# Six PSUM banks and 448-column matmuls for the down tiles of a product-key expert layer

### Which function is being tuned?

```python
def _peer(x, wq, sub_keys, down, up):
    ...
    s = jnp.einsum('thcd,hcnd->thcn', qry, sub_keys).astype(jnp.float32)
    s1, i1 = lax.top_k(s[:, :, 0], PEER_TOPK)
    s2, i2 = lax.top_k(s[:, :, 1], PEER_TOPK)
    ...
    gate = jax.nn.softmax(top_s, axis=-1)
    ...
        a = jax.nn.gelu(jnp.einsum('ted,td->te', down[eb], tb).astype(jnp.float32), approximate=False)
        return jnp.einsum('te,ted->td', (a * gb).astype(up.dtype), up[eb])
```

### What does the change do?

Down tiles 36 to 121 (`WIDE`, empty before) take the high products as one matmul of 448 columns; ScalarE copies one half of the result out, VectorE adds the other, and `Gelu` then runs on the sum in `H`, three tiles later. From tile 32 on the down tiles rotate over six banks instead of two. The gathers and their products are spread evenly from tile 42 to 119; the gathers of the up rows start at up tile 8. Up tiles 118 and 119 are done chunk by chunk together, psS's chunks first, and the folds and the low parts of the last eight tiles are put in another order.

```diff
-WIDE = []
-APART_AT = [42 + 2 * k for k in range(SPAN)] + [74 + 3 * k for k in range(SPAN)]
+WIDE = list(range(36, 122))
+APART_AT = [42 + 77 * q // (APART - 1) for q in range(APART)]
-RAISE_AT = [62 + 7 * q // 4 for q in range(APART)]
+RAISE_AT = [8 + 5 * q for q in range(10)] + [58 + 57 * q // 21 for q in range(APART - 10)]
+FOLD_ORDER = (2, 3, 4, 5, 0, 1, 6, 7)
+ROTATE = 32
+GELU_LAG, SUM_LAG = 3, 2
+def down_bank(j):
+    return j % 2 if j < ROTATE else (j - ROTATE) % 6
+def gelu_order():
+    out = []
+    for j in range(E_TILES):
+        if j - GELU_LAG in WIDE:
+            out.append(j - GELU_LAG)
+        if j not in WIDE:
+            out.append(j)
+    return out
+GELUS = gelu_order()
+H_COUNT = [max(GELUS.index(i) for i in range(j + 1)) + 1 for j in range(E_TILES)]
...
-        if j + 4 < E_TILES - 4:
+        if j + 4 < FOLDED + 2:
             out.append(("act", j + 4))
+        if j in (FOLDED - DEPTH, FOLDED - DEPTH + 1):
+            first = FOLDED + 2 * (j - FOLDED + DEPTH)
+            out += [("late", first), ("late", first + 1)]
         if j == FOLDED - 1:
-            out += [("fold", c) for c in range(KD)]
+            out += [("fold", c) for c in FOLD_ORDER] + [("act", FOLDED + 2), ("act", FOLDED + 3)]
+            out += [("late", m) for m in range(FOLDED + 4, E_TILES - 1)]
...
                 if what == "down":
                     act.wait_ge(tile_used, DOWN + j + 1)
+                    src = chunk_bank(down_bank(j))
                     if j in WIDE:
-                        act.activation(H[:, j, 0:SD], psG[j % 2][:, S:S + SD], ACT.Copy).then_inc(h_low, 1)
-                    if j - 1 in WIDE:
-                        act.wait_ge(h_sum, WIDE.index(j - 1) + 1)
-                        act.activation(H[:, j - 1, 0:SD], H[:, j - 1, 0:SD], ACT.Gelu).then_inc(h_out, 1)
+                        act.activation(H[:, j, :], src[:, S:S + SD], ACT.Copy).then_inc(h_low, 1)
+                    if j - GELU_LAG in WIDE:
+                        act.wait_ge(h_sum, WIDE.index(j - GELU_LAG) + 1)
+                        act.activation(H[:, j - GELU_LAG, :], H[:, j - GELU_LAG, :], ACT.Gelu).then_inc(h_out, 1)
...
             def apply_gates(g):
                 if g % GROUPS == 0:
-                    dve.wait_ge(h_out, (half + 1) * HALF)
+                    dve.wait_ge(h_out, H_COUNT[(half + 1) * HALF - 1])
...
             def add_low(j):
                 dve.wait_ge(h_low, WIDE.index(j) + 1)
-                dve.tensor_tensor(H[:, j, 0:SD], psG[j % 2][:, 0:SD], H[:, j, 0:SD], ALU.add).then_inc(h_sum, 1)
+                dve.tensor_tensor(H[:, j, :], chunk_bank(down_bank(j))[:, 0:SD], H[:, j, :], ALU.add).then_inc(h_sum, 1)
...
                 if what == "down":
-                    if j - 1 in WIDE:
-                        add_low(j - 1)
                     rest(DOWN + j + 3)
+                    if j - SUM_LAG in WIDE:
+                        add_low(j - SUM_LAG)
...
                     if j in WIDE:
-                        pe.matmul(psG[j % 2][:].rearrange("p (b n) -> p b n", b=2)[:, :, 0:SD], wh[:, k, :],
+                        pe.matmul(out.rearrange("p (b n) -> p b n", b=2)[:, :, 0:SD], wh[:, k, :],
                                   b_two[:, :, k, 0:SD], start=k == 0, stop=False)
-                        mm = pe.matmul(psG[j % 2][:, S:S + SD], wl[:, k, :], b_hi[:, k, 0:SD], start=False,
-                                       stop=k == KD - 1)
+                        mm = pe.matmul(out[:, S:S + SD], wl[:, k, :], b_hi[:, k, 0:SD], start=False, stop=k == KD - 1)
...
+            def up(tiles):
+                for j in tiles:
+                    lo_wait(UP + j)
+                    pe.wait_ge(act_lo, j + 1)
+                for c in range(KD) if len(tiles) == 1 else FOLD_ORDER:
+                    if tiles[0] == 0 and c < WIDE_CHUNKS:
+                        bank_free(DOWN_LAST[c])
+                    for j in tiles:
+                        up_chunk(j, c)
...
+                elif what == "up" and j == FOLDED - 1:
+                    up((j - 1, j))
```

More of the change, by code:

```diff
@@ L256 @@
 FOLDED = E_TILES - LAST
+FOLD_ORDER = (2, 3, 4, 5, 0, 1, 6, 7)
[10 more added lines that the diff above has]
+            out.append(j)
+    assert sorted(out) == list(range(E_TILES))
+    return out
+GELUS = gelu_order()
+H_COUNT = [max(GELUS.index(i) for i in range(j + 1)) + 1 for j in range(E_TILES)]
+DOWN_BEFORE = [max((i for i in range(j) if down_bank(i) == down_bank(j)), default=None) for j in range(E_TILES)]
+DOWN_LAST = [max(i for i in range(E_TILES) if down_bank(i) == b) for b in range(6)]
 DECODE_AT = [22, 24] + [32 + 2 * k for k in range(DECODE - 2)]
@@ L363 @@
 TABLE_ORDER = table_order()
-def late_tiles(j):
-    first = E_TILES - LAST + 2 * (j + DEPTH - (E_TILES - LAST))
-    return range(max(first, E_TILES - LAST), min(first + 2, E_TILES - 1))
 class Steps:
@@ L471, in build @@
         of_token = sb("of_token", [P, 3 * SPAN])
-        raised_x = [sb(f"raised_x{i}", [P, D], at=R_at + (36 + 4 * i) * 1024) for i in range(SETS)]
+        raised_x = [sb(f"raised_x{i}", [P, D], at=at) for i, at in enumerate((B_at + 8192 + 4 * SD * 4, R_at + 36 * 1024))]
         turned_x = sb("turned_x", [P, KD, SD], at=R_at + 48 * 1024)
@@ L631, in chunk_bank @@
         def chunk_bank(c):
-            return (psS[:, 0:512], psS[:, 512:1024], psT[:, 0:512], psT[:, 512:1024], psG[0][:], psG[1][:],
+            return (psG[0][:], psG[1][:], psS[:, 0:512], psS[:, 512:1024], psT[:, 0:512], psT[:, 512:1024],
                     psO[:, 0:S], psO[:, S:2 * S])[c]
@@ L984, in _ @@
                     act.wait_ge(tile_used, DOWN + j + 1)
+                    src = chunk_bank(down_bank(j))
                     if j in WIDE:
-                        act.activation(H[:, j, 0:SD], psG[j % 2][:, S:S + SD], ACT.Copy).then_inc(h_low, 1)
-                    if j - 1 in WIDE:
-                        act.wait_ge(h_sum, WIDE.index(j - 1) + 1)
-                        act.activation(H[:, j - 1, 0:SD], H[:, j - 1, 0:SD], ACT.Gelu).then_inc(h_out, 1)
+                        act.activation(H[:, j, :], src[:, S:S + SD], ACT.Copy).then_inc(h_low, 1)
+                    if j - GELU_LAG in WIDE:
+                        act.wait_ge(h_sum, WIDE.index(j - GELU_LAG) + 1)
+                        act.activation(H[:, j - GELU_LAG, :], H[:, j - GELU_LAG, :], ACT.Gelu).then_inc(h_out, 1)
                     if j not in WIDE:
-                        act.activation(H[:, j, 0:SD], psG[j % 2][:, 0:SD], ACT.Gelu).then_inc(h_out, 1)
+                        act.activation(H[:, j, :], src[:, 0:SD], ACT.Gelu).then_inc(h_out, 1)
                     split(DOWN + j + DEPTH)
@@ L1000, in _ @@
                 elif what == "fold" and j < WIDE_CHUNKS:
-                    if j == 0:
+                    if j == FOLD_ORDER[0]:
                         act.wait_ge(act_lo, TURNED_H)
-                    act.wait_ge(chunk_done, j + 1)
+                    act.wait_ge(chunk_done, FOLD_ORDER.index(j) + 1)
                     act.activation(turned_x[:, j, :], chunk_bank(j)[:, SD:2 * SD], ACT.Copy).then_inc(fold_low, 1)
@@ L1030, in _ @@
                     split(UP + j + DEPTH)
-                elif what == "up":
-                    for late in late_tiles(j):
-                        split(UP + late)
                 elif what == "late":
@@ L1519, in fold @@
             def fold(c):
-                dve.wait_ge(fold_low, c + 1)
+                dve.wait_ge(fold_low, FOLD_ORDER.index(c) + 1)
                 dve.tensor_tensor(turned_x[:, c, :], chunk_bank(c)[:, 0:SD], turned_x[:, c, :], ALU.add).then_inc(folded, 1)
@@ L1538, in _ @@
                         rest(UP + j + 3)
-                    if j + DEPTH >= E_TILES - LAST:
-                        for late in late_tiles(j):
-                            rest(UP + late)
                 elif what == "late":
@@ L1911, in _, with bank_free @@
                             mm.then_inc(turn_done, 1)
+            def bank_free(j):
+                if j is None:
+                    return
+                if j in WIDE:
+                    pe.wait_ge(h_sum, WIDE.index(j) + 1)
+                else:
+                    pe.wait_ge(h_out, GELUS.index(j) + 1)
             def down(j):
@@ L1915, in down @@
                 lo_wait(n)
[L1916 to L1919, removed]
+                bank_free(DOWN_BEFORE[j])
+                if j == ROTATE:
+                    pe.wait_ge(score_out, PH * NT)
+                out = chunk_bank(down_bank(j))
                 wh = hi[hi_slot(n)][:].rearrange("p (k c) -> p k c", c=P)
@@ L1923, in down @@
                     if j in WIDE:
-                        pe.matmul(psG[j % 2][:].rearrange("p (b n) -> p b n", b=2)[:, :, 0:SD], wh[:, k, :],
+                        pe.matmul(out.rearrange("p (b n) -> p b n", b=2)[:, :, 0:SD], wh[:, k, :],
                                   b_two[:, :, k, 0:SD], start=k == 0, stop=False)
```

(24 more changed lines are left out.)

### What does the profiler show before the change?

The page is one execution under the profiler, slowest core; times in us unless marked ns, Lnnn a source line. Parts: engine busy times, 40 slices in busy tenths (PEclk is TensorE's granted clock), DMA queues, the critical chain, the costliest instruction groups (busy, mean ns, idle before and its releaser), DMA issues.

```text
span 1036.0 us, 20304 instructions
## 1 busy us (share of the span) xinstructions
PE 1009.8 (97%) x8228; PEld 949.7 (92%) x8228; DVE 799.9 (77%) x1380; ACT 534.9 (52%) x883; POOL 233.4 (23%) x231
## 2 busy tenths in 40 slices
PE   9999999999999999989999999999999999999967
PEld 8987888898799999989999999999999999999954
DVE  5667766846679999767999889677777878787764
ACT  5554545454365455566655555544444445554450
POOL 3000000100068894622222211010010122223200
PEclk9999999999999999999999999999999999999989
DMA  9943334642446567888888887677777788998931
GB/s 323 383 158 102 103 102 160 234 138 82 150 135 202 191 206 218 286 313 285 286 283 290 285 263 267 220 230 232 228 227 233 227 314 312 302 335 307 336 126 41
DMA packets 67261, 236.05 MB, mean 228 GB/s; under 512 B 9184, under 2 KB 9744, under 8 KB 66784
## 3 DMA queue, kind: packets, MB, share of 16 engines
q1 hardware_dynamic: 49536, 178.28, 51.7%
q0 software_dynamic: 17056, 55.94, 15.9%
q10 hardware_dynamic: 576, 0.52, 0.2%
HBM read 224.72 MB, written 8.39 MB: 225 GB/s over the span
## 4 chain that ended last, share of the span: by engine, by line
PE 89%; DMA 6%; DVE 2%; ACT 1%; issue 1%; SPq 0%; ACTq 0%
PE psG L1589 16%; PE psG L1591 15%; PE psG L1590 15%; PE psS L1990 5%; PE psG L1990 4%; PE psT L1990 4%; DMA raw<-in_up 3%; PE psO L1591 3%; PE psO L1589 3%; PE psO L1590 3%; PE psS L1991 2%; PE psG L1991 2%; PE psT L1991 2%; DMA raw<-in_down 2%; PE psO L1946 1%; PE psO L1947 1%
## 5 line engine op out<-in xcount | busy, mean ns | idle before, releaser
L797 ACT ACTIVATE hi<-raw 128x1024 fp32r<-128x1024 f32 x325 | 343.6, 1059 | 316.0 <-DMA raw<-in_up 168.0
L1049 DVE TENSOR_TENSOR lo<-raw,hi 128x1024 fp32r<-128x1024 f32 x291 | 353.5, 1219 | 81.0 <-ACT hi L797 80.2
L1589 PE MATMUL psG<-b_two,hi 128*128 128x224 f32 (+1 forms) x1088 | 302.9, 278 | 4.3 <-ACT H L991 3.9
L1591 PE MATMUL psG<-b_two,lo 128*128 128x224 f32 (+1 forms) x1088 | 299.1, 275 | 0.0
L1590 PE MATMUL psG<-b_two,hi 128*128 128x224 f32 (+1 forms) x1088 | 299.1, 275 | 0.0
L1589 PEld LDWEIGHTS psG<-b_two,hi 128*128 128x128 f32 x1088 | 208.7, 192 | 6.7 <-issue 3.8
L1590 PEld LDWEIGHTS psG<-b_two,hi 128*128 128x128 f32 x1088 | 208.8, 192 | 0.1
L1591 PEld LDWEIGHTS psG<-b_two,lo 128*128 128x128 f32 x1088 | 208.8, 192 | 0.0
L727 POOL TENSOR_TENSOR lo<-raw,hi 128x1024 fp32r<-128x1024 f32 x34 | 82.3, 2432 | 102.6 <-ACT hi L797 102.3
L1567 DVE TENSOR_TENSOR act_two<-H,act_two 128x224 fp32r<-128x224 f32 x128 | 49.2, 387 | 67.4 <-ACT act_two L1028 67.0
L1990 PE MATMUL psS<-act_two,hi 128*128 128x448 f32 x240 | 85.7, 387 | 2.2 <-DVE lo L1049 1.7
(11 more groups left out here) (367 smaller groups left out, 2050.0 us busy)
## 6 DMA issues: line engine op xcount, KB each, us to landing
raw<-in_down SPq DMA_DIRECT2D x128, 512.0 KB, 4.5
raw<-in_up SPq DMA_DIRECT2D x128, 512.0 KB, 4.5
raw<-in_w_stream SPq DMA_DIRECT2D x73, 512.0 KB, 3.8
one_kept<-one POOLq DMA_DIRECT2D x28, 256.0 KB, 4.6
one<-one_kept POOLq DMA_DIRECT2D x28, 256.0 KB, 4.3
w<-in_w SPq DMA_DIRECT2D x4, 512.0 KB, 12.4
xT<-in_xT SPq DMA_DIRECT2D x4, 256.0 KB, 5.6
memT<-in_memT SPq DMA_DIRECT2D x1, 1024.0 KB, 7.2
```

Of the source, the lines that this page charges most:

```text
L797: act.activation(hi[hi_slot(n)][:], raw[slot(n)][:], ACT.Copy).then_inc(hi_done, 1)
L1049: dve.tensor_tensor(lo[slot(n)][:], raw[slot(n)][:], hi[hi_slot(n)][:].bitcast(FP32), ALU.subtract)\
L1589: pe.matmul(out, hi_l, hi_r, start=start, stop=False)
L1591: return pe.matmul(out, lo_l, hi_r, start=False, stop=stop)
```

### How long did it take before?

| | |
|---|---|
| time, median of 3 runs | 1040.15 us (1039.81 to 1043.39) |
| the profiled execution: time, span | 1037.82 us, 1036.0 us |
| busy: PE, PEld, DVE, ACT, POOL | 1009.8, 949.7, 799.9, 534.9, 233.4 us |
| `rest`, lo 128x1024 on VectorE, mean | 1219 ns; 55 of them from 490 to 650 us |
| `product`, 128x1024 on VectorE, mean | 1217 ns; 19 of them from 490 to 650 us |
| low part of act_two, 128x224 on VectorE, mean | 387 ns |
| `Gelu` of a down tile, 128x224 on ScalarE, mean | 347 ns |
| down matmuls in 390:410, 430:450 and 450:470 us | 181, 156 and 174 |
| PE busy in 890:910, 930:950 and 970:990 us | 19.48, 19.78 and 19.07 us of 20 |
| 48 matmuls of `last` for psS, from 997.48 us on | 12.79 us in the chain of waits |
| 24 matmuls of `last` for psT, from 1022.20 us on | 5.60 us in the chain of waits |
| granted clock, 990:1010 and 1010:1036 us | 0.83 and 0.91 |

### What did the forecast say?

The prediction took TensorE as the bound where the change acts, with VectorE becoming it beside the gates. Its terms, -4 + 7 - 2.5 - 1.5 - 8 = -9 us, gave 1031 us, range 1017 to 1042 us.

### Did it help?

Change in run time: -1.3%.

The kernel after takes 1026.37 us, median of 4 runs (1024.71 to 1028.95), beside 1039.98 us for the kernel before in the same comparison (1036.91 to 1043.39). The ratio is 0.9871 with a 95% interval of 0.9833 to 0.9908: faster by about 13.4 us. The profiled execution of after took 1028.95 us and its span is 1026.8 us, so the two profiles differ by 9.2 us only: the profiled execution of after is the slowest of its four. The change touches nothing ahead of the first down tile, and there after lost 1.9 us (tile 0 is taken from its bank at 298.24 us before and at 300.12 us after); from tile 0 on it gained 11.0 us.

What follows compares the result with a forecast made beforehand.

Steps and rivals of the forecast that it cites:

- first and third term: Wide tiles ahead of the gates, 4 us less; even gathers around 430 to 470 us, about 2.5 us less.
- The end: End of the kernel: the 7.0 us wait for the folds nearly goes and the clock partly recovers, 8 us less for both.
- another reason: At the end: two tiles' chunks are folded while TensorE still multiplies, so the 7.0 us wait for folds should nearly go.
- Beside the gates: Gate stretch: VectorE becomes the bound, 168 us against 152 us of TensorE over 55 tiles; about 7 us more.
- the waits between engines that it named: Gate stretch: some waits between the engines, counted within the about 7 us more expected there.
- Ahead of the gates: Before the gate groups: 28 wide tiles keep their gain, 4 us; even gathers return about 2.5 us around 430 to 470 us.
- The 2.5 us: Around 430 to 470 us: even gathers give back most of 31 lost matmul slots of 0.11 us, about 2.5 us.
- The up stage: Late in the up stage: even gathers give back 1.5 us.

### Why was the prediction right in its time but not in all of its terms?

The forecast was 1031 us, 9 us less than before, and 1026.4 us was measured. Its terms were: 4 us less by wide down tiles ahead of the gate groups; 7 us more beside the gate groups (tiles 63 to 121), where VectorE would become the bound; 2.5 us less by even gathers around 430 to 470 us; 1.5 us less in the up stage; 8 us less at the end. In the two profiles the same stretches gave 3.2 us less for the first and third term together, nothing for the second, 0.4 and 7.9 us less for the last two. That the sum came near is in part luck: the 7 us that did not come stand against 4.4 us of forecast gains that did not come either.

**The main cause of the gain is the last 46 us and the up stage ahead of them, not the 86 wide tiles.** From the last down tile to the end of the span the kernel before took 372.0 us and the kernel after 363.8 us, 8.2 of the 11.0 us that the profiles show from the first down tile on. The four kernels that have both the new end and the even gathers took 362.2 to 363.8 us there, whatever their down tiles; with the old end and even gathers it was 369.0 us, with the new end and the old gathers 366.5 and 368.7 us. So the new order of the end is worth about 5 to 7 us and the even gathers 3 to 6 us, together 8 to 10, each figure from single executions. As whole kernels: with only the end put back, 3.6 us of gain were left of 13.4; with only the gathers put back 8.2; with the wide tiles taken out 10.2; with only the 28 wide tiles ahead of the gates, 13.6; and the new end alone gave 4.9. The three losses by removal (9.8, 5.2 and 3.2 us) add to more than 13.4 us; with intervals of 2 to 4 us on each side, whether the parts help one another beyond what the cuts show stays open.

**The end (forecast 8 us, measured 7.9): right in size, the reason only in part.** Before, TensorE stood for 7.0 us because VectorE came late to the folds. Its timeline there, without its small `act_two` operations:

```profile
986.39 2.35 DVE L1049 TENSOR_TENSOR lo<-raw,hi_last 128x1024 fp32r<-128x1024 f32 x2
988.66 1.28 DVE L1515 SCALAR_TENSOR_TENSOR raised_x<-rows,coefs,raised_x 128x1024 f32<-128x1024 f32 x1
...
990.16 2.35 DVE L1049 TENSOR_TENSOR lo<-raw,hi_last 128x1024 fp32r<-128x1024 f32 x2
...
992.74 2.35 DVE L1049 TENSOR_TENSOR lo<-raw,hi 128x1024 fp32r<-128x1024 f32 x2
...
995.31 1.22 DVE L1049 TENSOR_TENSOR lo<-raw,hi 128x1024 fp32r<-128x1024 f32 x1
...
996.75 0.68 DVE L1521 TENSOR_TENSOR turned_x<-psS,turned_x 128x224 f32<-128x224 f32 x2
```

These are seven low parts of late tiles and a raised row ahead of the first fold (`turned_x`). The chain of waits of the kernel after (start, duration, what) has four low parts there, and `last` starts 0.5 us after the start of the last folded matmul (988.9 us):

```profile
983.91 2.27 DVE lo L1071 x2
986.18 0.30 DVE act_two L1586
986.48 2.27 DVE lo L1071 x2
988.76 0.61 DVE turned_x L1543 x2
989.41 5.86 PE psS L1997 x24
995.33 5.81 PE psS L1997 x24
```

By distances between starts the 6.8 us are made up of three low parts and three `act_two` operations that now come behind the folds (3.4 + 0.9 us), one raised row that the even gathers put elsewhere (1.2 us), and 1.3 us by which VectorE reached the first late low part sooner, measured against the last folded matmul; before, it had stood idle for 2.76 us, until 983.51 us, behind ScalarE and a transfer of 8.15 us, while after, its last such idle time ended at 973.94 us. With only the end put back as before, the wait was 4.9 us.

The forecast gave another reason: that two tiles are multiplied chunk by chunk together, so that the first chunks can be folded while TensorE still multiplies. The folds never waited for these chunks. The last folded matmul into psS ended at 988.53 us before and at 985.35 us after, and the first fold started at 996.75 and 988.67 us, without idle time of VectorE in front of it. What was missing was VectorE's time, not early chunks; no kernel with the new order and without the pairing was run.

The 48 matmuls behind the pause also got faster, 5.86 + 5.81 = 11.67 us instead of 12.79 us. The granted clock shows why. The windows of before, the pause and then those 48 matmuls:

```profile
990.00:997.48 7.48, 0.46 (x5) 0.27 (x4) 7.48 (x12) 6.21 (x17) 0.00 (x0) 0.74 0.36 133
997.48:1010.26 12.78, 12.78 (x50) 10.36 (x51) 3.48 (x9) 2.51 (x4) 0.00 (x0) 0.88 0.00 0
```

and those of after over the same matmuls:

```profile
989.40:995.30 5.90, 5.86 (x24) 4.44 (x25) 5.67 (x11) 5.63 (x12) 0.00 (x0) 1.00 0.52 178
995.30:1001.10 5.80, 5.77 (x26) 4.74 (x27) 1.92 (x4) 1.67 (x2) 0.00 (x0) 1.00 0.01 3
```

Before, the granted clock was 0.50, the 1.2 GHz level, from 994 us, in the pause, to 1000 us, and full from 1002 us on, 0.88 on average over the 48 matmuls; without the pause it was full throughout. With the end put back the pause, the 0.88 and 12.78 us for these matmuls were back. So 6.8 us come from the wait and 1.1 us from the clock.

**Beside the gates (forecast 7 us more, measured no difference): the mechanism right, the term mis-sized.** VectorE did become the bound, as was forecast: with additions in the gate stretch VectorE is busy for 158 of 160 us and TensorE idle for 8; with the wide form ahead of the gates only, VectorE has 17.5 us to spare, and the stretch takes the same (172.4 and 171.5 us); with the addition cut to 32 columns the stretch is 5.3 us shorter. What failed is the price of an instruction in a full queue. The forecast took 0.39 us for an addition and 1.22 us for a product, their mean durations. The timeline of VectorE of the kernel after shows the price from start to start:

```profile
601.91 1.22 DVE L1071 TENSOR_TENSOR lo<-raw,hi 128x1024 fp32r<-128x1024 f32 x1
603.05 0.38 DVE L1506 TENSOR_TENSOR H<-psT,H 128x224 f32<-128x224 f32 x1
603.35 0.68 DVE L1501 TENSOR_TENSOR H<-psO,H 128x512 f32<-128x512 f32 x1
603.95 1.22 DVE L1071 TENSOR_TENSOR lo<-raw,hi 128x1024 fp32r<-128x1024 f32 x1
605.08 0.38 DVE L1506 TENSOR_TENSOR H<-psG,H 128x224 f32<-128x224 f32 x1
605.38 1.21 DVE L1512 TENSOR_TENSOR rows<-rows,x_apart 128x1024 f32<-128x1024 f32 x1
606.51 0.68 DVE L1488 TENSOR_TENSOR one<-iota,i2T 128x1024 f16<-128x1024 f16 x1
607.12 0.42 DVE L1489 TENSOR_TENSOR same<-iota,i1T 128x512 f16<-128x512 f16 x1
607.57 0.69 DVE L1491 TENSOR_TENSOR one<-same,g_two 128x1024 f16<-128x1024 f16 x1
608.17 1.22 DVE L1071 TENSOR_TENSOR lo<-raw,hi 128x1024 fp32r<-128x1024 f32 x1
```

Each starts about 0.08 us before the end of the one ahead. A low part costs 1.14, an addition 0.30, a product 1.13, a gate group 0.60 + 0.61 + 0.45 + 0.60 = 2.26 us. With a gate group every 17/8 tiles and 23 products in 58 tiles a tile needs 1.14 + 0.30 + 1.06 + 0.45 = 2.95 us; measured were 171.48 / 58 = 2.96. Before, TensorE set the pace with 2.68 us of a tile and 0.50 us of a gate group (16 matmuls) every 17/8 tiles, 2.92 us, and the stretch gave 2.96 us as well. The equality is a coincidence of the two sums. The forecast's extra work was 55 x 0.39 + 4 x 1.22 = 26 us on top of 142; by starts, and with the 21 products that fell there instead of 23, it is 55 x 0.30 + 2 x 1.13 = 19 us, which makes 161 us, beside 160 before. The forecast's 168 us was already 8 above 160, so its 7 us held nothing for the waits between engines that it named, and none was needed: VectorE, as the bound, was idle for 2 of 160 us.

The Trainium skill ("Perfetto Trace Analysis", section "Optimizing Scalar/DVE Operations") says that a part of the fixed time in a profiled VectorE instruction overlaps with the next instruction; the trace agrees, by the 0.08 us above. The Trainium skill (the same page, section "Identifying the Most-Contended Engine") takes the busy share as a fair measure for VectorE but not for matmuls; here too, PE shows 97% in both kernels, while VectorE's share and the weight loads' tell the change of bound.

**Ahead of the gates (forecast 4 and 2.5 us, measured 3.2 together): the first term right, the second not.** A wide tile takes 2.50 us instead of 2.68, more than the 0.15 us counted on, and over the stretch the five kernels with wide tiles took 74.8 to 79.6 us, the three with narrow ones 79.4 to 80.6. The 2.5 us did not come: with even gathers, six banks and narrow tiles, tiles 35 to 63 took 80.5 us, beside 79.4 before. The slots lost around 430 to 470 us were filled there (182 matmuls in 430:450 and 182 in 450:470 us, beside 156 and 174: 32 lost before, where the forecast has 31), but 34 others were lost from 410 to 430 us, behind a transfer of 7.55 us. The forecast gave that recovery to the gathers alone. But before, TensorE waited 3.0 us between 430 and 476 us for ScalarE to empty one of two banks, and 3.4 us with only the new end put in; with six banks this wait was gone, with the old gathers too, though there 3.1 us of waits for low parts stood in its place. The step that failed is the cause of the lost slots: they were lost to the wait for one of two banks, and the six banks end it. The stretch has 3.4 us of spread with one and the same code.

**The up stage (forecast 1.5 us, measured 0.4 in the two profiles): right as to sign.** With the old gathers put back into the whole change the stage took 4.1 us longer, with the rest unchanged; beside the kernel before, the stage took 0.3 to 2.1 us less in the kernels with even gathers. With the old gathers the DMA engines were busy for 0.90 of the time from 860 to 960 us, beside 0.84 after, and the largest wait of the stage, 3.6 us, is that of the pair of tiles 118 and 119, which starts only when the low parts of both are there, behind a late transfer. What late gathers cost thus depends on the new end too; how much was not taken apart.

### What carries over to other kernels?

Count the work of the engine that would become the bound by distances between starts in a full stretch, not by mean durations: 55 additions at 0.30 instead of 0.39 us make 5 us, most of a term of 7 us. A saving on the busiest engine is worth no more than what the next one can take: here the wide form takes a tile of TensorE from 2.92 to 2.74 us and one of VectorE from 2.65 to 2.95 us. A pause of an engine near the end, behind work that others could have done later, is the cheaper thing to look for, and it pays twice where the clock falls in the pause (here 6.8 and 1.1 us).

### What was not expected?

- Two engines' bounds can meet: 2.92 us (TensorE) and 2.95 us (VectorE) a tile gave 171.4 to 172.4 us for the stretch with the wide form, without it in the same kernel, and before.
- One idle time of 3.57 us of VectorE at the entrance of the stretch that it bounds went with a stretch that was 2.9 us longer, with 0.6 us more busy time. It goes back to one transfer of 7.65 us.
- The tile of 24 matmuls of 224 columns takes 2.68 us (0.112 us each) and that of eight pairs of 448 and 224 columns 2.50 us (0.31 us a pair), so the wide form saves 0.18 us a tile, though it moves the same number of columns.
